# Weight chunks packed by partition in DRAM as bf16, and loaded from SyncE's queue

## The diff under test

The w_out staging writes wos in chunks in which each partition's 8192 values of a chunk are contiguous, by four DMAs for each 128 rows in place of one. A second scratch tensor, wis, holds w_in in the same layout as bf16; it is filled by DRAM to DRAM DMAs on GpSimd's queue, the 11 chunks of the first layer at the start, those of the second two at a time between projection and attention of the first layer's tiles. Loads of w_in and wos chunks are issued on SyncE's queue; the memory projection's (w_mkv) stay on GpSimd's.

```diff
-    wos = dram("wos", [NL, D, D], BF16, kind="Internal")
+    wos = dram("wos", [NL, 4, 128, 8192], BF16, kind="Internal")
+    wis = dram("wis", [NL, 11, 128, 8192], BF16, kind="Internal")
...
+            flat = wbuf[s][:].rearrange("p c n -> p (c n)")
             if kind == "in":
-                src = w_in[l][:, ci * 512:(ci + 1) * 512]
-                rd = ()
+                SP.dma(flat, wis[l, ci], ds_w[s], reads=(wisB[l][ci],), writes=(wB[s],))
             elif kind == "out":
-                src = wos[l][:, ci * 512:(ci + 1) * 512]
-                rd = (wosB[l],)
+                SP.dma(flat, wos[l, ci], ds_w[s], reads=(wosB[l],), writes=(wB[s],))
             else:
                 src = w_mkv[l][:, ci * 512:(ci + 1) * 512]
-                rd = ()
-            GP.dma(wbuf[s][:], src.rearrange("(c p) n -> p c n", p=128), ds_w[s], reads=rd, writes=(wB[s],))
+                GP.dma(wbuf[s][:], src.rearrange("(c p) n -> p c n", p=128), ds_wg[s], writes=(wB[s],))
             wstate["next_issue"] = k + 1
+
+        def convert_w_in(l, ci):
+            GP.dma(wis[l, ci].rearrange("p (c n) -> p c n", n=512),
+                   w_in[l][:, ci * 512:(ci + 1) * 512].rearrange("(c p) n -> p c n", p=128),
+                   ds_cv[l][ci], writes=(wisB[l][ci],))
...
+        for ci in range(11):
+            convert_w_in(0, ci)
+        cv_todo = [(l_, ci_) for l_ in range(1, NL) for ci_ in range(11)]
...
-                SP.dma(wos[l][c * 128:(c + 1) * 128, :], st_t[:], ds_st[s], reads=(st_B,), writes=(wosB[l],))
+                for oc in range(4):
+                    SP.dma(wos[l, oc][:, c * 512:(c + 1) * 512], st_t[:, oc * 512:(oc + 1) * 512], ds_st[s], reads=(st_B,), writes=(wosB[l],))
...
+              while cv_todo and cv_todo[0][0] <= l:
+                  convert_w_in(*cv_todo.pop(0))
...
+                  for _ in range(2):
+                      if cv_todo:
+                          convert_w_in(*cv_todo.pop(0))
                   gC = [gen_C(n, j) for j, n in enumerate(cset)]
```

More of the change, by code:

```diff
@@ L191, in build_program @@
         ds_w = [DSem(sem(f"d_w{i}")) for i in range(NWS)]
+        ds_wg = [DSem(sem(f"d_wg{i}")) for i in range(NWS)]
         ds_x = [DSem(sem(f"d_x{i}")) for i in range(2)]
@@ L229, in build_program @@
         wosB = [B() for _ in range(NL)]
+        wisB = [[B() for _ in range(11)] for _ in range(NL)]
+        ds_cv = [[DSem(sem(f"d_cv{l_}_{c_}")) for c_ in range(11)] for l_ in range(NL)]
         xsB = [[B() for _ in range(NB0)] for _ in range(max(NL - 1, 1))]
```

## The program it belongs to

```python
def encoder_layer(x, mem, ...):                     # x (b, s, 2048), w_in (2048, 5632), w_out (2048, 2048)
    h = rmsnorm(x, norm_in)
    p = jnp.einsum('bsd,de->bse', h, w_in)
    q, k, v, gate_a, conv_b, conv_c, conv_h, gate_c, mq, gate_m = split_cols(p)
    ...                                             # rope on q and k
    attn = rmsnorm(window_attention(q, k, v, sink), g_attn) * jax.nn.silu(gate_a)   # |i-j| <= 128
    conv = conv_b * short_conv(conv_c * conv_h, conv_w)                             # width 3
    conv = rmsnorm(conv, g_conv) * jax.nn.silu(gate_c)
    ...                                             # xo: attention to 256 memory tokens
    mixed = jnp.concatenate([attn, conv, xo], axis=-1)
    return x + jnp.einsum('bse,ed->bsd', mixed, w_out)
```

## Baseline

| | |
|---|---|
| median of the times | 7697.45 us (7691.91 to 7702.99) |
| profiled execution, its own time | 7688.57 us |
| span of the profile (slowest core) | 7687.0 us |
| spans of the cores | 7612.6 to 7687.0 us |
| PE busy | 5002.8 us (65%) |
| DVE busy | 2279.7 us (30%) |
| ACT busy | 1597.3 us (21%) |
| software DMA queue (GpSimd) | 700.47 MB, 47.4% of the DMA engines' time |
| hardware DMA queue (SyncE) | 312.62 MB, 11.7% |
| chain that ended last | DMA 48%, PE 34%, DVE 9%, issue 5% |

### One profiled run, no edit

The page is one execution under the profiler, slowest core; times in us unless marked ns, Lnnn a source line. Parts: engine busy times, 40 slices in busy tenths (PEclk is TensorE's granted clock), DMA queues, the critical chain, the costliest instruction groups (busy, mean ns, idle before and its releaser), DMA issues.

```text
span 7687.0 us, 74313 instructions; the slowest of 8 cores (7612.6 to 7687.0 us)
## 1 busy us (share of the span) xinstructions
PE 5002.8 (65%) x25592; PEld 2369.0 (31%) x25592; DVE 2279.7 (30%) x4577; ACT 1597.3 (21%) x2381; POOL 514.9 (7%) x576
## 2 busy tenths in 40 slices
PE   0276767585767667676857686766757585767755
PEld 0132333232333333233323233332323232333322
DVE  1223231323232332323232224233232323233322
ACT  0111211212131212122122113121212212131211
POOL 0000000000000000000000000000000000000000
PEclk9987788797878787787978787878878797877777
DMA  5665566573747475655747573737465573737465
GB/s 192 174 121 126 94 178 105 160 120 119 134 116 145 105 161 101 171 103 161 122 144 133 122 129 118 142 101 158 105 158 104 160 120 116 136 105 153 106 152 129
DMA packets 551306, 1017.83 MB, mean 132 GB/s; under 512 B 15012, under 2 KB 428964, under 8 KB 519840
## 3 DMA queue, kind: packets, MB, share of 16 engines
q0 software_dynamic: 486624, 700.47, 47.4%
q1 hardware_dynamic: 64320, 312.62, 11.7%
HBM read 1316.08 MB, written 85.98 MB: 182 GB/s over the span
## 4 chain that ended last, share of the span: by engine, by line
DMA 48%; PE 34%; DVE 9%; issue 5%; ACT 3%; POOL 1%; SPq 0%; DVEq 0%; ACTq 0%; POOLq 0%
PE mm L749 32%; DMA wbuf<-w_in 15%; DMA zm<-zr 10%; DMA zp<-zr 10%; DMA xbuf<-xs 3%; DMA wbuf<-wos 3%; DMA xbuf<-xin 3%; DMA xbuf<-w_out 3%; DVE hs L749 2%; DVE cva L749 2%; DVE cvb L749 2%; PE tp L749 2%; ACT junk L749 1%; DMA y<-xbuf 1%; DMA xs<-xbuf 1%
## 5 line engine op out<-in xcount | busy, mean ns | idle before, releaser
L749 PE MATMUL mm<-wbuf,hT 128*128 128x512 bf16 x16608 | 3978.8, 403 | 465.9 <-DMA wbuf<-w_in 295.0
L749 PEld LDWEIGHTS mm<-wbuf,hT 128*128 128x128 bf16 x16608 | 1684.4, 103 | 2674.2 <-issue 1011.7
L749 PE MATMUL tp<-ident,hs 128*128 128x128 bf16 x2240 | 260.3, 309 | 1474.5 <-DVE hs L749 916.6
L749 PEld LDWEIGHTS tp<-ident,hs 128*128 128x128 bf16 x2240 | 227.2, 143 | 1513.9 <-issue 1513.9
L749 ACT ACTIVATE PT<-sp,kb_s 128x512 bf16<-128x512 f32 x792 | 479.0, 694 | 446.7 <-PE sp L749 435.2
L749 DVE SCALAR_TENSOR_TENSOR gsr<-xo,mm 128x512 bf16<-128x512 f32 x280 | 192.6, 688 | 1204.3 <-ACT xo L749 1201.7
L749 PE MATMUL ob<-vr,PT 128*128 128x65 bf16 x3168 | 197.5, 224 | 398.0 <-DVE attn L749 397.9
L749 ACT ACTIVATE xo<-mm,scr 128x512 f32<-128x512 f32 x280 | 193.2, 690 | 1176.0 <-PE mm L749 1176.0
L749 DVE TENSOR_TENSOR xbuf<-mm,xbuf 128x512 f32<-128x512 f32 x264 | 182.1, 690 | 845.9 <-PE mm L749 641.6
L749 POOL DMA_DIRECT2D wbuf<-w_in x198 | 226.8, 1145 | 2989.2 <-PE mm L749 2837.4
L749 ACT ACTIVATE junk<-xbuf 128x2048 bf16<-128x2048 f32 x106 | 202.2, 1908 | 1042.4 <-DVE xbuf L749 437.6
(11 more groups left out here) (77 smaller groups left out, 2531.7 us busy)
## 6 DMA issues: line engine op xcount, KB each, us to landing
wbuf<-w_in POOLq DMA_DIRECT2D x198, 2048.0 KB, 16.3
wbuf<-wos POOLq DMA_DIRECT2D x132, 2048.0 KB, 10.7
xbuf<-xin SPq DMA_DIRECT2D x70, 1024.0 KB, 9.2
xbuf<-xs SPq DMA_DIRECT2D x66, 1024.0 KB, 8.5
xs<-xbuf SPq DMA_DIRECT2D x34, 1024.0 KB, 8.8
xbuf<-w_out SPq DMA_DIRECT2D x32, 1024.0 KB, 5.8
y<-xbuf SPq DMA_DIRECT2D x32, 1024.0 KB, 6.9
zm<-zr SPq DMA_DIRECT2D x66, 254.0 KB
```

What stands on the lines that cost most here:

```text
L749: inst = getattr(engine, name)(*a, **kw)
```

## Measured

Slower: a run takes 6.4% more time than it did.

The changed kernel is slower: its time is 1.0639 times that of the kernel before, 95% interval 1.0572 to 1.0707. Against 7697 us that is about 8189 us; the median of all its executions was 8378 us. In many executions the cores of a die are held back at a lower granted clock (0.81 in place of 0.98 in a projection), for the whole run or a stretch of it, and the profiled one of the changed kernel (span 8457.7 us) is such a one; so from here on a kernel's time is that of the dies that were not (7635 us before, 8140 us after), and durations within it are read from cores and layers that were not.

A forecast was written before the change was run, and what follows sets the result against it. Pace set by nearly gapless TensorE in projections, the zm and zp copy chain in attention, and a serial w_out load loop at the start; 7697 - 300 + 490 + 190 + 220 + 60 + 25 = 8382 us, range 8000 to 8720.

The forecast's parts named there:

- the first block's copies are no longer hidden: Attention stage: zm and zp copies stand behind a load awaiting the projection's last matmul; about 27 us times 18 tiles, +490 us.
- the fourth block's copies: Attention stage: these copies wait behind output loads that wait for TensorE's interleaved matmuls; 12 us times 16 tiles, +190 us.
- cheaper loads: Projections: half the bytes and no casting per w_in load; 220 us of 295.0 plus 80 us for output projection, -300 us.
- four stores in a row: Start: each w_out row block's four stores wait for one another; three more cost 7 us, times 32, +220 us.
- eleven conversions beside the start: Start: the first layer's w_in conversions share the DMA engines with the w_out staging; +60 us by estimate.
- the second layer's conversions: Conversions of the second layer's w_in cost perhaps 25 us more.
- The strongest way to the other side: TensorE and VectorE work absorbs late copies, 370 us of weight waits go, start hides: about 7450 us; over 2% faster 0.06.

## Afterwards

### Why the prediction was right, and where its terms were off

The prediction said slower, about 8380 us, because weight loads would block short copies in SyncE's in-order queue and the start would grow, by more than the cheaper loads give back. That is what happened. The comparison of the kernels puts the changed one at 1.0639 times before (1.0572 to 1.0707), about 8189 us, inside the range of 8000 to 8720 us but some 190 us below the middle: the loss was forecast as 685 us and is about 490 us.

**The main cause.** Two losses, less a gain. The attention and output stages grew by 611 us and the start by 335 us, while the projections shrank by 405 us, from 3265 to 2860 us. The attention stage grew because output weight loads, which wait for TensorE to free a buffer, stand ahead of the conv copies zm and zp on SyncE. With the changed kernel's loads moved back to GpSimd's queue and nothing else changed, the kernel took 7595 us in place of 8140 us (0.9947 of before), and with the wos loads of the old kernel moved to SyncE and nothing else changed, it took 1.062 times its time. VectorE's wait for the last copy went from 65.9 us to 737.0 us.

How late the convolutions start, in us after the end of the projection, mean of the eight full tiles of the first layer, in four kernels (cores 4, 5, 0 and 0):

| | block 1 | block 2 | block 3 | block 4 | end of the tile |
|---|---|---|---|---|---|
| before | 6.4 | 39.5 | 77.8 | 121.9 | 185.1 |
| changed | 33.7 | 66.7 | 105.2 | 159.6 | 220.5 |
| changed, first block's copies ahead of the last two loads of the projection | 6.4 | 39.6 | 77.7 | 133.0 | 194.3 |
| the same copies one load later | 6.6 | 46.0 | 84.5 | 140.2 | 200.8 |

**Step: the first block's copies are no longer hidden, 27 us for each of 18 tiles, +490 us.** Right, in mechanism and in size. The first convolution starts 27.3 us later than before, and the next two stay 27 us late. With these copies put ahead of the projection's last two loads, and the rest as changed, the attention stage gave back 499 us (3242 in place of 3741 us), though the projections then lost 338 us. Put one load later, the copies gave back only 353 us: the two output loads then land beside the second block's copies, of which those into zm hold the queue for 20.1 us in place of 13.7 us, and all that follows is 6 us later.

**Step: the fourth block's copies, 12 us for each of 16 tiles, +190 us.** Right in mechanism, a little high. There are 15 full tiles, and in them the fourth block falls back by another 10 us (37.7 us late after 27.4 us). With the first block's copies early the attention stage was still 112 us longer than before; that is net of shorter waits for output loads (74.9 us before, 33.2 us there), so that the delay itself costs about 150 us, an estimate from these numbers.

**Step: cheaper loads, -300 us.** The term that was furthest off, too low by about 160 us. The projections alone fell by 405 us, and TensorE's wait for output loads by 54 us (74.9 to 20.6 us). I had credited 220 of the 295.0 us in which TensorE waited for w_in; all but 3.8 us went, and the granted clock of a projection rose from about 0.95 to 0.98. The gain is that of the packed bf16 chunks and not of the queue: with all loads back on GpSimd's queue the projections took 2857 us, as in the changed kernel (2860 us). That the old kernel's projections fell by 166 us when only its wos loads were moved to SyncE was not foreseen; whether the emptier queue of GpSimd or the absence of copies during the projection did it was not tested.

**Step: four stores in a row, +220 us.** Too high: with one store in place of four the start fell by 143 us. The stores do wait for each other, but a quarter lands in 1.8 us, not the 2.3 us I took; and I charged three more stores, 7 us, without taking off that the first one is shorter as well (four at 2.3 us less the old 2.9 us are 6.3 us). Four at 1.8 us less 2.9 us are 4.3 us, 138 us for 32 row blocks. That this comes so near to 143 us is partly luck, because a quarter took about 10 us while the conversions ran.

**Step: eleven conversions beside the start, +60 us.** The weakest term. The conversions alone, added to the old kernel, lengthened its start from 370 to 539 us, +169 us. I had read a loop that waits most of its time as one that leaves room, but each of its loads is on the path by itself: with the DMA engines' share at 1.04 in place of 0.57, a w_out load took 14.4 us in place of 5.8 us. The two errors at the start offset: +280 us expected, +335 us found (169 us for the conversions, 143 us for the four stores, 17 us for the packed layout, the rest is the spread between cores).

**Step: the second layer's conversions, +25 us.** Not tested alone. In the changed kernel the full tiles with conversions in their attention stage took 219 to 222 us (first layer, core 5), those without 219 to 223 us, so they cost next to nothing there, beside a stage that waits for copies. They show once that wait is gone: with all loads back on GpSimd's queue the tiles with conversions took 203 to 210 us and those without 182 to 187 us (first layer, core 7; 190 us with a single conversion), and of the 111 us by which that kernel's attention stages (3241 us) still exceed those of before (3130 us) 98 us lie in the first layer, where the conversions run.

**The strongest way to the other side**, late copies absorbed by other work (7450 us), was not true: of the 37.7 us by which the fourth block's convolution is late, 35.4 us are left at the end of the tile. That the start hides behind other work was not true either.

So the range was met with the right mechanism, and partly by luck in the size: the loads were credited too little, the stores charged too much and the conversions too little.

On the copies' own length: the four take 29.8 us for 512 KB in all, because a copy of 127 rows (254 KB) takes 13.1 us while a weight load of 2048 KB takes 8.0 us. The Trainium skill, page "DMA: Bandwidth & Descriptors", section "Why a DMA increments its semaphore by 16 and not by 1", says that a transfer over 127 partitions is put on one DMA engine of the 16. The trace agrees as far as it goes: 254 KB in 13.1 us is 19.9 GB/s, against 262 GB/s for the weight load (2048 KB, taken as 2.1 MB, in 8.0 us), a factor of 13, and in three windows within such copies of the kernel before (1744 to 1757, 1759 to 1771 and 1777 to 1789 us, core 4) the mean share of the 16 engines was 0.06 to 0.07, where one engine of 16 is 0.0625. No run here changed the number of rows.

### What to carry to other kernels

Before moving a prefetch to another engine's queue, list what stands behind it there: a load that waits for a buffer holds up every later DMA of that engine, and a short copy that was hidden behind a projection of 180 us can come onto the path without a byte more being moved. Where long loads and short copies must share a queue, put each behind what is ready earlier, and look at what each new place delays: with the copies one place too early TensorE waited 315.7 us for its loads here, and one place later 14.4 us, but then the output loads slowed the next copies. Change layout and queue apart: here the layout gave the whole gain of the projections and the loads' place on SyncE's queue made the loss of the attention stage. The packed chunks on the old queue, with one store in place of four, were not tried together. And price a background transfer by the latency it adds to each step of a serial loop beside it, not by the bandwidth that loop leaves unused.

### What the runs showed of the hardware

- A casting DRAM to DRAM transfer (float32 to bf16, 4 MB read and 2 MB written, 11 in a row) made loads of 1 MB on another queue land 2.5 times as late: 5.8 to 14.4 us (medians of 32 loads) in the old kernel; in the changed kernel with one packed store they took about 19 us while it ran.
- A chunk of 2 MB of bf16 that is contiguous by partition landed in 8.0 us from the hardware queue and in 8.6 us from the software queue; the same chunk cast from float32 on the software queue took 16.3 us, and the old bf16 layout with rows of 1 KB 10.7 us from the software and 8.6 us from the hardware queue.
- A copy of 127 rows (254 KB) took 13.1 us with the 16 DMA engines' share at 0.06 to 0.07. Such a copy and the copy of one row that waits for it held SyncE's queue for 13.7 us, and for 20.1 us when two weight loads of 2048 KB had been issued 5 us before.
